# Rotary partner rows from a permutation matmul instead of a VectorE stream shuffle

**Profiler page.** The page is one execution under the profiler, slowest core; times in us unless marked ns, Lnnn a source line. Parts: engine busy times, 40 slices in busy tenths (PEclk is TensorE's granted clock), DMA queues, the critical chain, the costliest instruction groups (busy, mean ns, idle before and its releaser), DMA issues.

```text
span 782.0 us, 11378 instructions
## 1 busy us (share of the span) xinstructions
PE 735.8 (94%) x4136; PEld 565.2 (72%) x4136; DVE 406.0 (52%) x808; ACT 303.6 (39%) x490; POOL 12.5 (2%) x42
## 2 busy tenths in 40 slices
PE   4888999999999889989979999999999999999995
PEld 3555556767766667766868888888888888888884
DVE  3866568797989554555266323233232335434444
ACT  6336353544443424343276333333322333221223
POOL 6000000000000000000000000000000000000000
PEclk9898899999999999989989999999999999999999
DMA  9935007070624252364302433333333334333202
GB/s 305 358 95 142 20 0 211 7 215 24 191 85 129 83 164 82 107 242 159 111 27 65 124 98 90 107 91 97 95 93 107 90 99 121 95 107 84 78 0 108
DMA packets 103847, 88.05 MB, mean 113 GB/s; under 512 B 2980, under 2 KB 93192, under 8 KB 103816
## 3 DMA queue, kind: packets, MB, share of 16 engines
q1 hardware_dynamic: 103816, 87.65, 36.8%
HBM read 85.55 MB, written 2.10 MB: 112 GB/s over the span
## 4 chain that ended last, share of the span: by engine, by line
PE 84%; DVE 9%; issue 2%; ACT 2%; DMA 1%; DVEq 0%; SPq 0%; POOL 0%; ACTq 0%; POOLq 0%
PE ps L1257 47%; PE ps L1278 21%; PE ps L1363 3%; PE ps L1308 3%; DMA adaw<-in_w_ada 1%; PE ps L1526 1%; PE ps L1435 1%; PE ps L1582 1%; DVE w_lo L785 1%; PE ps L1459 1%; PE ps L1508 1%; PE ps L1408 1%; PE ps L1572 1%; PE ps L1590 1%; DVE top L1004 1%
## 5 line engine op out<-in xcount | busy, mean ns | idle before, releaser
L1257 PE MATMUL ps<-h_hi,w_hi 128*128 128x512 f32 x576 | 236.2, 410 | 1.8 <-ACT gate_ffn L707 1.1
L1257 PE MATMUL ps<-h_hi,w_lo 128*128 128x512 f32 x576 | 226.6, 393 | 0.0
L1257 PE MATMUL ps<-h_lo,w_hi 128*128 128x512 f32 x576 | 226.3, 393 | 0.0
L785 DVE TENSOR_TENSOR w_lo<-w_raw,w_hi 128x1024 fp32r<-128x1024 f32 (+1 forms) x110 | 130.5, 1188 | 140.0 <-ACT w_hi L433 139.9
L433 ACT ACTIVATE w_hi<-w_raw 128x1024 fp32r<-128x1024 f32 (+1 forms) x110 | 111.9, 1028 | 96.8 <-PE ps L1278 91.7
L1257 PEld LDWEIGHTS ps<-h_hi,w_hi 128*128 128x128 f32 x576 | 109.5, 190 | 41.2 <-issue 19.5
L1257 PEld LDWEIGHTS ps<-h_hi,w_lo 128*128 128x128 f32 x576 | 109.1, 189 | 23.8
L1257 PEld LDWEIGHTS ps<-h_lo,w_hi 128*128 128x128 f32 x576 | 109.5, 190 | 21.5 <-issue 0.9
L1278 PE MATMUL ps<-w_hi,h_hi 128*128 128x512 f32 x240 | 94.7, 395 | 3.2 <-DVE h_lo L792 2.4
L1278 PE MATMUL ps<-w_lo,h_hi 128*128 128x512 f32 x240 | 94.1, 392 | 0.0
L1278 PE MATMUL ps<-w_hi,h_lo 128*128 128x512 f32 x240 | 93.9, 391 | 0.0
(11 more groups left out here) (224 smaller groups left out, 702.7 us busy)
## 6 DMA issues: line engine op xcount, KB each, us to landing
w_raw<-in_w_ffn_in SPq DMA_DIRECT2D x44, 512.0 KB, 3.8
w_raw<-in_w_in SPq DMA_DIRECT2D x28, 512.0 KB, 6.4
w_raw<-in_w_ffn_out SPq DMA_DIRECT2D x22, 512.0 KB, 3.5
adaw<-in_w_ada SPq DMA_DIRECT2D x20, 512.0 KB, 5.1
act<-in_w_ada SPq DMA_DIRECT2D x12, 512.0 KB, 9.0
res<-in_x SPq DMA_DIRECT2D x8, 512.0 KB, 5.0
adaw<-in_w_ada SPq DMA_DIRECT2D x4, 1024.0 KB, 5.2
act<-in_w_ada SPq DMA_DIRECT2D x4, 1024.0 KB, 5.3
```

Of the source, the lines that this page charges most:

```text
L785: V.tensor_tensor(w_lo[slot][:, 0:n], w_raw[slot][:, 0:n], w_hi[slot][:, 0:n].bitcast(f32), ALU.subtract).then_inc(lo_ok, 1)
L1257: last = mm(ps[bank][0:rows, :], a, b, start=(k == 0 and n == 0), stop=(k == KT - 1 and n == 2))
```

**Starting point.**

- time before, median of 3: 782.43 us (776.58 to 783.74)
- profiled execution, its own time: 783.74 us
- its span in the profile: 782.0 us
- granted TensorE clock, mean: 0.969
- TensorE (PE) busy: 735.8 us, 94%
- VectorE (DVE) busy: 406.0 us, 52%
- ScalarE (ACT) busy: 303.6 us, 39%
- GpSimd (POOL) busy: 12.5 us, 2%
- chain that ended last, by engine: PE 84%, DVE 9%, issue 2%, ACT 2%, DMA 1%

**Task.**

```python
def partial_rope(x, positions):
    d = x.shape[-1]
    rot = d // ROPE_FRACTION
    half = rot // 2
    ...
    x1, x2, xp = xf[..., :half], xf[..., half:rot], xf[..., rot:]
    out = jnp.concatenate([x1 * cos - x2 * sin, x2 * cos + x1 * sin, xp], axis=-1)
    return out.astype(x.dtype)

# dsa_mixer
    q = partial_rope(q.reshape(B, T, ATT_HEADS, ATT_HEAD_DIM), positions)
    k = partial_rope(k.reshape(B, T, ATT_HEADS, ATT_HEAD_DIM), positions)
    q_idx = partial_rope(q_idx.reshape(B, T, IDX_HEADS, IDX_DIM), positions)
    k_idx = layernorm(k_idx, k_norm_w, k_norm_b)
    k_idx = partial_rope(k_idx[:, :, None, :], positions)[:, :, 0, :]
    ...
    # indexer scores, causal top-k, softmax attention over the chosen keys
# reference
    h = rmsnorm(x, norm_pre_mix[layer]) * (1.0 + sc_m) + sh_m
    proj = h @ w_in[layer]
    o_hg = hgrn2_mixer(...)
    o_att = dsa_mixer(...)
    y = jnp.concatenate([o_hg, o_att], axis=-1) @ w_out[layer]
    # gated residual add, then a SwiGLU feed-forward block
```

**Patch.** The partner rows come from TensorE: a matmul with a permutation matrix (`swap_head`, 32 x 32; `swap_idx`, 128 x 128), built by GpSimd at the start, writes them to a PSUM bank, and VectorE's second product reads them there. The two shuffle patterns go. The rotation of an attention head moves from the end of the head before it to the start of its own, and TensorE's partner matmuls stand around the first projection steps of that head.

```diff
+            step(pool.memset(swap_head[:, :], 0.0))
+            for lo in range(2):
+                step(pool.affine_select(out=swap_head[:, 16 * lo:16 * lo + 16], ...))
+            step(pool.memset(swap_idx[:, :], 0.0))
+            for lo in range(2):
...
+                step(pool.affine_select(out=v, in_=v, ...))
...
-            def rotate(dst, cos, sin, n, t1, t2):
-                V.stream_shuffle(t2, dst, PARTNER_IDX).then_inc(idx_swap, 1)
+            def rotate(dst, partner, cos, sin, n, t1, t2):
                 V.tensor_tensor(t1, dst, cos, ALU.mult)
-                ve.wait_ge(idx_swap, n + 1)
-                V.tensor_tensor(t2, t2, sin, ALU.mult).then_inc(idx_t, 1)
+                V.tensor_tensor(t2, partner, sin, ALU.mult).then_inc(idx_t, 1)
                 ve.wait_ge(idx_t, n + 1)
                 V.tensor_tensor(dst, t1, t2, ALU.add).then_inc(idx_ok, 1)

             def rotate_iq(n, at):
-                ve.wait_ge(idx_raw, n + 2)
+                ve.wait_ge(idx_swap, at + 1)
                 if at:
                     ve.wait_ge(idx_ok, at)
-                rotate(iq[:, n * SEQ:(n + 1) * SEQ], cos_i, sin_i, at, o_n, r_tmp2)
+                rotate(iq[:, n * SEQ:(n + 1) * SEQ], ps[6 - n % 2][:, :], cos_i, sin_i, at, o_n, r_tmp2)
...
+            ve.wait_ge(idx_swap, 3)
             ve.wait_ge(ikn_ok, 1)
             ve.wait_ge(idx_ok, 2)
-            rotate(r_tmp[kd, :], cos_i[kd, :], sin_i[kd, :], 2, r_tmp2[kd, :], relu[0][kd, :])
+            rotate(r_tmp[kd, :], ps[7][kd, :], cos_i[kd, :], sin_i[kd, :], 2, r_tmp2[kd, :], relu[0][kd, :])
...
-            def att_rotate(h):
+            def att_body(h, first, last):
                 rot = slice(0, 32)
                 for n, dst in enumerate((aq, ak)):
+                    if last:
+                        split_x_lo(n)
+                    ve.wait_ge(a_swap, h * 2 + (n + 1))
                     if n:
-                        wait_apart(a_rope, h * 2 + n)
-                    wait_apart(a_raw, h * 3 + (n + 1))
-                    V.stream_shuffle(tot[rot, :], dst[rot, :], PARTNER_HEAD).then_inc(a_swap, 1)
+                        ve.wait_ge(a_rope, h * 2 + n)
                     V.tensor_tensor(f_w[rot, :], dst[rot, :], cos_h[rot, :], ALU.mult)
-                    ve.wait_ge(a_swap, h * 2 + (n + 1))
-                    V.tensor_tensor(tot[rot, :], tot[rot, :], sin_h[rot, :], ALU.mult).then_inc(a_t, 1)
+                    V.tensor_tensor(tot[rot, :], ps[6][rot, :], sin_h[rot, :], ALU.mult).then_inc(a_t, 1)
                     ve.wait_ge(a_t, h * 2 + (n + 1))
                     V.tensor_tensor(dst[rot, :], f_w[rot, :], tot[rot, :], ALU.add).then_inc(a_rope, 1)

-            def att_body(h, first, last):
-                if first:
-                    att_rotate(0)
-                if last:
-                    split_x_lo(0)
-                    split_x_lo(1)
                 split_lo(h * 3 + (G_ATT + 4), 1)
...
                     split_lo(h * 3 + (G_ATT + 6), 0)
-                    att_rotate(h + 1)
                 adaln_set(h)
...
+            def idx_partner(n, at):
+                te.wait_ge(idx_raw, n + 2)
+                if n >= 2:
+                    te.wait_ge(idx_ok, n - 1)
+                mm(ps[6 - n % 2][:, :], swap_idx[:, :], iq[:, n * SEQ:(n + 1) * SEQ], start=True,
+                   stop=True).then_inc(idx_swap, 1)
...
             mm(ps[7][kd, :], ones[kd, kd], ikw[kd, :], start=True, stop=True).then_inc(ikm_mm, 1)
+            idx_partner(0, 0)
+            idx_partner(1, 1)
             te.wait_ge(iksq_ok, 1)
             te.wait_ge(ikc_ok, 1)
             mm(ps[7][kd, :], ones[kd, kd], relu[0][kd, :], start=True, stop=True).then_inc(ikv_mm, 1)
             hg_project(0, 0, 5)
+            te.wait_ge(ikn_ok, 1)
+            mm(ps[7][kd, :], swap_idx[kd, kd], r_tmp[kd, :], start=True, stop=True).then_inc(idx_swap, 1)
+            idx_partner(2, 3)
+            idx_partner(3, 4)
             te.wait_ge(idx_ok, 3)
             mm(ps[7][:, :], dup[kd, :], r_tmp[kd, :], start=True, stop=True).then_inc(ikd_mm, 1)
...
             def att_body(h, first, last):
+                def partner(n, src):
+                    te.wait_ge(a_raw, h * 3 + (n + 1))
+                    if n:
+                        te.wait_ge(a_rope, h * 2 + n)
+                    te.sem_inc(te_waits, 1)
+                    mm(ps[6][0:32, :], swap_head[:, :], src[0:32, :], start=True, stop=True).then_inc(a_swap, 1)
...
                     te.wait_ge(mod_ok, h + (HG_HEADS + 1))
+                partner(0, aq)
                 te.wait_ge(a_raw, h * 3 + 3)
-                fill(0, 5)
+                fill(0, 2)
+                partner(1, ak)
+                fill(2, 5)
                 out_fill(0)
                 te.wait_ge(a_rope, h * 2 + 2)
                 logits(0)
```

More of the change, by code:

```diff
@@ L59 @@
 LEVELS = 10
-PARTNER_HEAD = [(r + 16) % 32 for r in range(32)]
-PARTNER_IDX = [r ^ 8 if r < 16 else r for r in range(32)]
 ROUNDS = TOPK // 8
@@ L103, in build @@
         dup = sb("dup", P)
+        swap_head = sb("swap_head", 32, parts=32)
+        swap_idx = sb("swap_idx", P)
         prm_rows = sb("prm_rows", P)
@@ L395, in _ @@
                                       ident[0:IDX_DIM, 0:IDX_DIM]))
+            step(pool.memset(swap_head[:, :], 0.0))
+            for lo in range(2):
+                step(pool.affine_select(out=swap_head[:, 16 * lo:16 * lo + 16], in_=swap_head[:, 16 * lo:16 * lo + 16],
+                                        compare_op=ALU.not_equal, fill=1.0, base=0 if lo else -16,
+                                        pattern=[[-1, 16]], channel_multiplier=1))
+            step(pool.memset(swap_idx[:, :], 0.0))
+            for lo in range(2):
+                v = swap_idx[:, :].rearrange("p (b n) -> p b n", b=2)[:, :, 8 * lo:8 * lo + 8]
+                step(pool.affine_select(out=v, in_=v, compare_op=ALU.not_equal, fill=1.0, base=0 if lo else -8,
+                                        pattern=[[-IDX_DIM, 2], [-1, 8]], channel_multiplier=1))
             step(pool.memset(bias_t[0], 0.0))
```

**Outcome.** The kernel now needs 1.1% more time.

The kernel with the change took 788.68 us (median of 4 runs, 786.9 to 792.75); the kernel before 782.0 us (4 runs). The ratio is 1.0113, with a 95% interval of 1.0084 to 1.0144: slower by 1.1%, some 8.8 us. These two medians are only 6.7 us apart; over all 21 executions of the changed kernel on record the mean is 790.0 us, 9.0 us above the mean of the four before (781.1 us), which is near the ratio. The profiled execution took 791.68 us, its span is 789.7 us, the mean granted TensorE clock 0.980 (0.969 before, in the slowest of its four executions).

The account below looks back on a forecast made before the run. The prediction took TensorE, busy for 94% of the span, as the bound where the change acts. Indexer 2.3, heads 0 to 2 6.7 and last head 2.6 us summed to 11.6 us more, so 794 us, range 786 to 800 us.

Parts of the forecast that it names:

- A plain float32 matmul of 512 columns costs 1.1 us whatever its rows: TensorE's 13 new matmuls: each 32-row one costs the same 1.12 us as the existing sum of squares over 128 partitions.
- The indexer costs 2.3 us: Indexer: five partner matmuls, 5.6 us, fill TensorE's waits of 1.8 us (rotated key) and 1.5 us (squares); net +2.3 us.
- other way: Both stages: matmuls fill all four gaps, 8.2 us, three fewer shuffles save 2.2 us; +4.2 us, 786.6 us; chance of same 0.23.
- Heads 0 to 2 cost 6.7 us: First three attention heads: six matmuls add 6.7 us; projection steps cover the rotation, so nothing waits and nothing is given back.
- The last head costs 2.6 us: Last head, without projection: first partner fills a 2.4 us gap, second waits for the 2.0 us rotation, then takes 1.1 us; +2.6 us.
- The gaps of the two stages sum to 8.2 us: Indexer and attention heads: TensorE's gaps there, read from the table of its waits, sum to only 8.2 us.

**Why the prediction came out near, and which steps of it failed.**

The forecast was 794 us, 11.6 us slower; measured were 788.7 us, 8.8 us slower by the ratio (6.6 to 11.3). The main cause is as forecast: eight matmuls in the attention heads went onto TensorE, which sets the end there, and what they took off VectorE was not on the path. With the heads' part alone the kernel took 794.72 us against 780.28 us, 14.4 us more. The indexer's part alone took 776.95 us, 3.4 us less, and hides part of it. That the total came out near is luck in part: the forecast had the indexer 5.7 us too slow (+2.3 instead of -3.4 us) and the heads 5.1 us too fast (+9.3 instead of +14.4 us), and the two errors nearly cancel.

- **A plain float32 matmul of 512 columns costs 1.1 us whatever its rows: nearly.** Two 32-row ones without a wait took 1.83 us, 0.9 us each.
- **The indexer costs 2.3 us (five matmuls, 5.6 us, less gaps of 3.3 us): failed, with the wrong sign.** The step counted a gap by its length only. In the kernel before, TensorE's granted clock was 0.50 to 0.52 for some 6 us after each of the two gaps of 1.5 and 1.8 us; with the gaps filled it was 1.00 and the stretch took 17.8 us instead of 22.3 us. That the clock does it, and not the shuffles saved, was shown by the kernel before with five matmuls of a constant put at the same places: all shuffles kept, the rotated key ready as late as before, and yet 2.3 us faster (0.5 to 4.3). The shorter VectorE chain adds about 1.3 us in the profile. The forecast had that only in its other way and not in its sum, and took VectorE for an engine that waits most of the time; in this stretch VectorE was busy for 15.8 of 22.3 us, and TensorE's second gap ended only when VectorE had rotated the key.
- **Heads 0 to 2 cost 6.7 us, since projection steps cover the rotation: failed in the cover.** The two steps between the partner matmuls were taken to hide a rotation of 2.0 us. Their six matmuls start 0.23 us apart, 1.4 us in all, so a gap of 0.5 to 0.6 us stands in each head, and each begins its logits 2.8 to 3.0 us later instead of 2.2 us, 8.8 us in all. Another 0.4 us per head is lost behind the start of the logits.
- **The last head costs 2.6 us: mis-sized.** Two matmuls of 1.1 us and a rotation of 2.0 us against a gap of 2.4 us make 1.8 us, so the 2.6 us do not follow from the forecast's own terms. From the last product of the head before to the output tile behind this head it was 25.8 us after and 22.2 us before, 3.6 us more. That the second partner matmul would wait for the first rotation was forecast; that this rotation stands on VectorE behind the low part of an output tile was not counted. The wait was 3.5 us.
- **The gaps of the two stages sum to 8.2 us: misread.** The waits of 1.5, 1.8, 2.4 and 2.5 us were counted. The attention heads had three more, 2.8 us ahead of the 16 gate products between the first two heads, 1.1 us behind them and 0.8 us behind the last head. The gap of 2.5 us at the logits, which the forecast had in the last head, lies in the first; it stayed, as forecast (2.7 us after). None of this changes the sum of 11.6 us.
- **Moved place against moved work.** With the heads' matmuls and rotation left at the end of the head before, where the shuffles stood, the kernel took 791.22 us, 11.1 us slower than before: the matmuls cost most of it wherever they stand (7.3 us for four pairs), and the later place costs some 3.5 us more.

The forecast's other way, 786.6 us, had all four gaps filled and VectorE's chain shorter. In the indexer that is what came, and the clock gave more on top; in the heads new gaps came.

In the profiles the heads' stretch grew by 14.4 us: 8.8 us at the start of the first three heads, 1.2 us behind the start of their logits, 3.6 us in the last head and 0.8 us at the 16 gate products between the first two heads and their waits. What stays open is the last of these. Behind the same wait of 2.8 us these products took 5.4 us at a granted clock of 0.68 in the kernel before, but 3.8 us at 1.00 where only the heads were changed and 6.6 us at 0.56 where only idle matmuls were added in the indexer. One execution of each kernel was profiled; 19 executions of the kernel before had mean clocks of 0.972 to 0.984 and took 777.93 to 783.45 us, the lowest clock in the slowest, so such differences come without a change too. Why the clock falls behind a wait in one execution and not in another is not shown.

**What to carry to other kernels.**

Work moved from an engine that is off the path to the one that sets the end costs its own time there, unless it falls into a gap; price each stage by itself, as one can win what another loses. A short gap of TensorE can cost more behind it than in it: look at the granted clock right after the gap, and if it is at the lower level, filling the gap with matmuls that are needed anyway can be worth more than its length. That holds only where the slowed matmuls do not run into the next wait: behind the indexer's first gap they did, and the low clock there cost nothing. When covering a wait with matmuls, count by the distance of their starts and not by the length of their records.

**What the runs showed of the hardware.**

TensorE's clock fell to 0.50 behind gaps of only 1.5 and 1.8 us in the indexer, and stayed there for about 6 us of dense matmuls each time. With the first gap filled by idle matmuls, and the second cut to 1.5 us, it stayed at 1.00 through the stretch. So the length of the gap alone does not decide it: behind the same wait of 2.8 us, between the first and the second attention head, the clock was 1.00 with only the heads changed and 0.56 with only idle matmuls added in the indexer. Work of no use, five matmuls of about 1 us each, made the kernel 0.3% faster (0.06% to 0.55%).
